# A float32 decoder layer with 32 experts on one core: low weight parts moved to one engine, second raw buffers, a folded norm scale, and clears in another stage

**Trace summary.** How to read it: one execution, slowest core, us unless ns; L and a number is a source line. 1 busy time by engine, 2 the same in 40 slices (tenths; PEclk the granted TensorE clock), 3 DMA queues, 4 the chain that set the end, 5 groups by cost and what they waited for, 6 DMA issues and landing times. The chain is left out here.

```text
span 2619.8 us, 34911 instructions
## 1 busy us (share of the span) xinstructions
PE 2210.0 (84%) x11980; PEld 1892.4 (72%) x11981; DVE 1359.8 (52%) x1537; ACT 1231.2 (47%) x1453; POOL 864.7 (33%) x645
## 2 busy tenths in 40 slices
PE   2699999997799999995999389999999898999900
PEld 2488878886677777774888278888888787888800
DVE  7411222222688888885666654443445545444357
ACT  3211110000688888884333045555656666655433
POOL 4200000000566666661111033333333434342346
PEclk9999999999899999997999579999999999999955
DMA  5344331112533333302333257666577979775776
GB/s 224 105 120 121 112 96 41 40 40 56 167 73 73 73 73 73 73 9 61 121 112 98 111 211 270 240 240 256 212 267 253 327 256 326 263 266 213 275 295 250
DMA packets 177259, 425.30 MB, mean 162 GB/s; under 512 B 10144, under 2 KB 42912, under 8 KB 173088
## 3 DMA queue, kind: packets, MB, share of 16 engines
q1 hardware_dynamic: 151232, 333.50, 38.1%
q0 software_dynamic: 15408, 56.11, 6.5%
q10 hardware_dynamic: 10544, 34.74, 3.4%
HBM read 332.03 MB, written 92.27 MB: 162 GB/s over the span
## 5 line engine op out<-in xcount | busy, mean ns | idle before, releaser
L479 PE MATMUL p_proj_ps<-h_tr,p_w_hi 128*128 128x512 f32 x1536 | 475.9, 391 | 11.6 <-DVE p_w_lo L363 11.6
L1411 DVE TENSOR_TENSOR e_w_lo<-w_raw,e_w_hi 128x2048 fp32r<-128x2048 f32 x128 | 306.8, 2438 | 296.4 <-ACT e_w_hi L1372 296.4
L625 POOL TENSOR_TENSOR a_share<-a_share,a_left 128x512 f32<-128x512 f32 (+2 forms) x320 | 331.8, 1041 | 211.2 <-DVE a_left L690 202.4
L1372 ACT CAST e_w_hi<-w_raw 128x2048 fp32r<-128x2048 f32 x192 | 356.0, 1907 | 92.3 <-PEq L74 54.5
L1346 POOL TENSOR_TENSOR e_w_lo<-w_raw,e_w_hi 128x2048 fp32r<-128x2048 f32 x64 | 300.0, 4708 | 228.4 <-ACT e_w_hi L1372 228.4
L479 PEld LDWEIGHTS p_proj_ps<-h_tr,p_w_hi 128*128 128x128 f32 x1536 | 288.4, 188 | 71.7 <-issue 12.1
L479 PE MATMUL p_proj_ps<-h_tr,p_w_lo 128*128 128x512 f32 x768 | 299.7, 390 | 0.0
L1462 PE MATMUL e_half_ps<-e_w_hi,e_tok_tr 128*128 128x256 f32 x1536 | 280.3, 281 | 0.0
L1462 PE MATMUL e_out_ps<-e_w_hi,e_hid_tr 128*128 128x512 f32 x768 | 264.6, 416 | 0.0
L690 DVE TENSOR_TENSOR_SCAN a_left<-a_keep,a_left,a_zero_ps 128x513 f32<-128x513 f32 x192 | 239.8, 1268 | 26.5 <-ACT a_keep L671 26.5
L1462 PE MATMUL e_gate_ps<-e_w_hi,e_tok_tr 128*128 128x512 f32 x768 | 251.4, 399 | 2.4 <-DVE e_tok_tr L1416 2.4
(11 more groups left out here) (217 smaller groups left out, 3964.6 us busy)
## 6 DMA issues: line engine op xcount, KB each, us to landing
w_raw<-w_gate_in SPq DMA_DIRECT2D x32, 2048.0 KB, 10.3
w_raw<-w_up_in SPq DMA_DIRECT2D x32, 2048.0 KB, 11.4
w_raw<-w_down_in SPq DMA_DIRECT2D x32, 2048.0 KB, 8.9
y_scratch<-e_result ACTq DMA_DIRECT2D x48, 512.0 KB, 7.6
qk_scratch<-p_qk_out SPq DMA_DIRECT2D x32, 512.0 KB, 3.6
p_w_raw<-w_in_in POOLq DMA_DIRECT2D x25, 512.0 KB, 4.8
n_rows<-x_in SPq DMA_DIRECT2D x4, 2048.0 KB, 16.7
h_scratch<-n_rows SPq DMA_DIRECT2D x16, 512.0 KB, 2.6
```

The costliest lines, as they stand in the source:

```text
L479: last = pe.matmul(proj_ps[tg][:], w[parity][:, k, :], h[:, k, tg * BANK:(tg + 1) * BANK], start=n == 0, stop=n == len(terms) - 1)
L625: pool.tensor_tensor(share_now, share_now, left[n % E_BUFS][:, i, after], ALU.mult).then_inc(weighted, 1)
L1372: act.copy(part(hi[w], h), part(raw[w], h)).then_inc(hi_ready[w], 1)
L1411: dve.tensor_tensor(part(lo[w], h), part(raw[w], h), part(hi[w], h).bitcast(F32), ALU.subtract).then_inc(lo_ready[w], 1)
```

**Timings so far.**

| | us |
|---|---|
| median of 3 runs | 2619.28 (2619.24 to 2620.84) |
| the profiled execution | 2621.33, its span 2619.8 |
| low weight parts in the experts, 2048 columns each | VectorE 2.28 (median of 128), GpSimd 4.61 (median of 64) |
| busy in the span: TensorE, VectorE, ScalarE, GpSimd | 2210.0, 1359.8, 1231.2, 864.7 |

**Task.**

```python
def reference(...):
    h = layer_norm(x, ln0_g, ln0_b)
    proj = h @ w_in[l]                                   # 1024 -> 3072
    cb, cc, cx, q, k, v = split(proj)                    # 512 columns each
    conv_out = cb * causal_short_conv(cc * cx, conv_w[l])
    attn_out = stick_breaking_attention(q, k, v)         # 8 heads of 64, causal
    mixed = concatenate([rms_norm(conv_out, g_conv[l]), rms_norm(attn_out, g_attn[l])], axis=-1)
    mix = mixed @ w_out[l]
    h = layer_norm(DEEPNORM_ALPHA * h + mix, ln_mix_g[l], ln_mix_b[l])
    ffn = moe(h, router_w, router_b, w_gate[l], w_up[l], w_down[l])
    return layer_norm(DEEPNORM_ALPHA * h + ffn, ln_ffn_g[l], ln_ffn_b[l])

# moe: each token picks the best of 8 groups, then 2 of the group's 4 experts; rows are
# sorted by expert, padded to blocks of 128, and each block goes through its expert:
#   yb = (silu(xb @ w_gate[e]) * (xb @ w_up[e])) @ w_down[e]
# out = sum over a token's two rows of weight * yb
```

**Change tried.**

- Experts: gate and up have two raw buffers each, one for even and one for odd experts; down keeps one. The loads of gate and up of expert e + 2 are issued when the low part of expert e is made, that of down of expert e + 1 when down's low part of expert e is made. The walk over the experts goes in pairs.
- Experts: VectorE makes all low parts, in quarters of 1024 columns. Within a block its order is the first half of the product, two quarters of gate, the second half of the product, the low parts of the hidden rows, a quarter of gate, the tokens, a quarter of gate, four of up and four of down. GpSimd only gathers. ScalarE loads a function table at the start of the stage.
- Routing: loads the raw weights of the first expert, and gate and up of the second.
- Mixing: the gain is applied within the high part (ScalarE, scale) and the low part (VectorE, multiply and subtract), and the first tile's channels are split before the weights.
- Clears: all 64 blocks of the result buffer are cleared in the attention stage, two after each group of 512 tokens of a head; the clears at the end of the experts' stage are gone.

Hunks that only rename or pass arguments are left out.

```diff
--- before.py
+++ after.py
@@ -573,6 +574,9 @@
         valued = m_.sem("a_valued")
         half_ready, out_ready = m_.sem("a_half_ready"), m_.sem("a_out_ready")
         out_sent = [m_.sem(f"a_out_sent{i}") for i in range(2)]
+        zero_row_ready, y_cleared = m_.sem("a_zero_row_ready"), m_.sem("a_y_cleared")
+        clears = SLOTS // P
+        per_group = -(-clears // (TG * HEADS))
 
         with nc.Block() as block:
 
@@ -599,14 +603,20 @@
                         sp.wait_ge(out_ready, g + 1)
                         sp.dma_start(mixed_dram[row:row + HEAD_DIM, group * BANK:(group + 1) * BANK],
                                      head_out[g % 2][:]).then_inc(out_sent[g % 2], 16)
+
+                        sp.wait_ge(zero_row_ready, 1)
+                        for n in range(per_group * g, min(per_group * (g + 1), clears)):
+                            sp.dma_start(y_dram[n * P:(n + 1) * P, :], zero_row[:]).then_inc(y_cleared, 16)
                     if head + 2 < HEADS:
                         stage_in(head + 2)
                 for b in range(2):
                     sp.wait_ge(out_sent[b], 16 * (TG * HEADS // 2))
+                sp.wait_ge(y_cleared, 16 * clears)
 
             @block.gpsimd
             def _(pool):
                 pool.memset(hidden_f[:], 0.0).then_inc(const_ready, 1)
+                pool.memset(zero_row[:], 0.0).then_inc(zero_row_ready, 1)
                 for i in range(K_BUFS):
                     pool.memset(keep[i][:, :, BANK:], 1.0).then_inc(ones_ready, 1)
                 pool.wait_ge(const_ready, 1)
@@ -890,10 +900,6 @@
                 load_row(act, shift[:], ln_b, params_landed)
                 act.preload_act_table_set("sqrt_and_others")
                 act.wait_ge(const_ready, 3)
-                for k in range(KC):
-                    act.wait_ge(w_gained, k + 1)
-                    act.copy(w_hi[:, k, :], w_raw[:, k, :]).then_inc(w_hi_ready, 1)
-
                 act.sem_inc(squared, 2)
                 act.sem_inc(rms_root, 1)
                 act.sem_inc(tr_copied, 1)
@@ -930,7 +940,13 @@
                     act.copy(logits[:, bass.ds(t, 1), :].rearrange("p t e -> p (t e)"), logit_ps[:, 0:EXPERTS]
                              ).then_inc(logits_copied, 1)
 
-                skewed(act, (0, split), (1, scale_residual), (1, normalise), (2, copy_transpose), (3, copy_logits))
+                split(0, 0, 0)
+                act.wait_ge(row_gain_landed, 16)
+                act.wait_ge(w_landed, 16)
+                for k in range(KC):
+                    act.activation(w_hi[:, k, :], w_raw[:, k, :], ACT.Copy, scale=row_gain[:, k:k + 1]
+                                   ).then_inc(w_hi_ready, 1)
+                skewed(act, (0, split_next), (1, scale_residual), (1, normalise), (2, copy_transpose), (3, copy_logits))
 
             @block.vector
             def _(dve):
@@ -939,16 +955,6 @@
                 dve.sem_inc(conv_added, 1)
                 dve.wait_ge(row_gain_landed, 16)
                 dve.wait_ge(w_landed, 16)
-                for k in range(KC):
-                    dve.tensor_scalar(w_raw[:, k, :], w_raw[:, k, :], row_gain[:, k:k + 1], None, ALU.mult
-                                      ).then_inc(w_gained, 1)
-                    if k:
-                        dve.wait_ge(w_hi_ready, k)
-                        dve.tensor_tensor(w_lo[:, k - 1, :], w_raw[:, k - 1, :], w_hi[:, k - 1, :].bitcast(F32),
-                                          ALU.subtract).then_inc(w_lo_ready, 1)
-                dve.wait_ge(w_hi_ready, KC)
-                dve.tensor_tensor(w_lo[:, KC - 1, :], w_raw[:, KC - 1, :], w_hi[:, KC - 1, :].bitcast(F32),
-                                  ALU.subtract).then_inc(w_lo_ready, 1)
 
                 def split(t, b, use):
                     dve.wait_ge(squared, t + 3)
@@ -985,8 +995,14 @@
                     dve.wait_ge(scaled, t + 1)
                     dve.tensor_tensor(rows[b][:], rows[b][:], gain[:], ALU.mult).then_inc(gained, 1)
 
+                split(0, 0, 0)
+                for k in range(KC):
+                    dve.wait_ge(w_hi_ready, k + 1)
+                    dve.scalar_tensor_tensor(w_lo[:, k, :], w_raw[:, k, :], row_gain[:, k:k + 1],
+                                             w_hi[:, k, :].bitcast(F32), ALU.mult, ALU.subtract
+                                             ).then_inc(w_lo_ready, 1)
                 dve.wait_ge(params_landed, 48)
-                skewed(dve, (0, split), (1, normalise))
+                skewed(dve, (0, split_next), (1, normalise))
 
             @block.tensor
             def _(pe):
@@ -1099,9 +1115,9 @@
             @block.sync
             def _(sp):
                 load_row(sp, bias[:], router_b, bias_landed)
-                for w in range(3):
-                    sp.dma_start(raw[w][:], first_weights[w].rearrange("(k p) n -> p k n", p=P)
-                                 ).then_inc(raw_landed[w], 16)
+                for w, expert in ((0, 0), (1, 0), (2, 0), (0, 1), (1, 1)):
+                    sp.dma_start(raw[w][expert][:], first_weights[w][expert].rearrange("(k p) n -> p k n", p=P)
+                                 ).then_inc(raw_landed[w][expert], 16)
 
             @block.scalar
             def _(act):
@@ -1281,9 +1295,13 @@
         gated_ready, hidden_ready = m.sem("e_gated_ready"), m.sem("e_hidden_ready")
         hid_turned, hid_hi_ready, hid_ready = m.sem("e_hid_turned"), m.sem("e_hid_hi_ready"), m.sem("e_hid_ready")
         down_made, result_ready, result_sent = m.sem("e_down_made"), m.sem("e_result_ready"), m.sem("e_result_sent")
-        zero_ready, y_cleared = m.sem("e_zero_ready"), m.sem("e_y_cleared")
         passed = [m.sem(f"e_passed{i}") for i in range(3)]
         gate, up, down = range(3)
+
+        def quarter(tile, q):
+
+            pieces = tile.shape[1] // 4
+            return tile[:, q * pieces:(q + 1) * pieces, :]
 
         def part(tile, h):
 
@@ -1301,34 +1319,46 @@
                                           "2 SEQ choices in blocks of 128 and a block for each idle expert "
                                           "are 63 blocks at most")
 
-            with engine.Fori(0, EXPERTS - 1) as expert:
+            def of_expert(expert, parity, half):
                 start, more = bounds(expert)
                 with engine.If(more > 0):
                     with engine.Fori(0, more) as k:
-                        slot(within(start + k), expert, None)
-                slot(within(start + more), expert, expert + 1)
+                        slot(within(start + k), expert, None, parity, half)
+                slot(within(start + more), expert, expert + 1, 1 - parity, half + parity)
+
+
+
+            with engine.Fori(0, EXPERTS // 2 - 1) as pair:
+                for parity in range(2):
+                    of_expert(2 * pair + parity, parity, pair)
+            of_expert(EXPERTS - 2, 0, EXPERTS // 2 - 1)
             start, more = bounds(EXPERTS - 1)
             with engine.Fori(0, more + 1) as k:
-                slot(within(start + k), EXPERTS - 1, None)
+                slot(within(start + k), EXPERTS - 1, None, 1, EXPERTS // 2 - 1)
             return start + more + 1
 
         with nc.Block() as block:
 
             @block.sync
             def _(sp):
-                with sp.Fori(0, EXPERTS - 1) as e:
-                    at = sp.snap(e + 1)
-                    for w, source in enumerate((w_gate, w_up, w_down)):
-                        sp.wait_ge(lo_ready[w], 2 * e + 2)
-                        sp.dma_start(raw[w][:], source[bass.ds(at, 1), :, :].rearrange("e (k p) n -> p (e k) n", p=P)
-                                     ).then_inc(raw_landed[w], 16)
-                idle = sp.value_load(idle_blocks[0:1, 0:1], min_val=1, max_val=SLOT_BLOCKS - EXPERTS)
-                sp.wait_ge(zero_ready, 1)
-                with sp.Fori(0, idle) as k:
-                    sp.dma_start(y_dram[bass.ds(sp.snap((SLOT_BLOCKS - 1 - k) * P), P), :], zero[:]
-                                 ).then_inc(y_cleared, 16)
-                sp.wait_ge(y_cleared, 16 * idle)
-                sp.sem_inc(passed[2], 1)
+                def load(w, expert, parity):
+                    sp.dma_start(raw[w][parity][:], (w_gate, w_up, w_down)[w][bass.ds(expert, 1), :, :].rearrange(
+                        "e (k p) n -> p (e k) n", p=P)).then_inc(raw_landed[w][parity], 16)
+
+                def next_of(expert, parity, has_second):
+
+                    for w in (gate, up):
+                        sp.wait_ge(lo_ready[w], 4 * expert + 4)
+                        if has_second:
+                            load(w, sp.snap(expert + 2), parity)
+                    sp.wait_ge(lo_ready[down], 4 * expert + 4)
+                    load(down, sp.snap(expert + 1), 0)
+
+                with sp.Fori(0, EXPERTS // 2 - 1) as pair:
+                    for parity in range(2):
+                        next_of(2 * pair + parity, parity, True)
```

(118 more changed lines are left out.)

**Outcome.** New time over old: 0.9677, so faster.

The kernel takes 2535.64 us (median of 4 runs, 2533.07 to 2537.29) where the kernel before took 2620.06 us beside it: a ratio of 0.9677, 95% interval 0.9664 to 0.9690, so 84.4 us less. The profiled execution has a span of 2534.1 us against 2619.8.

The account below looks back on a forecast made before the run. The prediction took TensorE as the experts' stage's limit, but for 56.8 us of waits on the product. Its sum was 2619.3 - 50 (experts) - 11 (mixing) + 4 (clears) = 2562 us, 8 times in 10 between 2535 and 2592.

Parts of the forecast that it names:

- TensorE is the limit in the experts' stage but for one repeated stall on the gated product: Experts' stage, 1520 to 2500 us: TensorE limits, except that it waits 16 times for VectorE's gated product, 56.8 us in all.
- The stall comes from gate weights that land late, and the second raw buffers and the order with the product first remove it: Experts' stage: late gate weights delay the product; second raw buffers and product first remove the wait, bound 57 us.
- VectorE's 12 quarters are a cost against the gain: Experts' stage: 12 quarters of about 1.2 us per expert on VectorE, some 17.5 us with other work, under TensorE's 20 us.
- The stage gains 50 us: Experts' stage: the gain taken after setting two new costs, VectorE's quarters and the transfers, against the bound of 57 us.
- and some more: Experts' stage: gain beyond the 57 us, because the granted clock dips after stalls; no size given.
- the 19.9 us that I allowed the one-block expert without its wait of 3.46 us: Experts' stage: time of consecutive one-block experts, 23.4 us before, if only the wait's end counted.
- About 360 GB/s is the ceiling, and so an expert with one block, right after another such, takes 20.5 us: Experts' stage transfers: 6.3 MB of weights and 1.05 MB of tokens and results take 20.4 us; experts go from 23.4 to 20.5 us.
- The mixing gains 11 us: Start of the mixing: first channels split first and one VectorE pass gone shorten TensorE's 27.2 us wait; 11 us gained.
- The last two clears cost 4 us: Attention stage: clears lie beside compute, but the last two, 1 MB, end after the last result; 4 us lost.
- The strongest other way: down's single raw buffer arrives late and holds the product back by 5 us or more: Experts' stage: VectorE waits for down's high part, delaying every one-block expert's product; ends at 2640 us; slower given 0.07.

**Why the prediction was right in direction, short in size and wrong on the cause.**

The main cause of the 84 us is that GpSimd no longer makes low weight parts (raw less high). In the kernel before it made those of the down weights. VectorE, whose subtraction for the gate weights started meanwhile, stood still while GpSimd's ran, came late with the gated product, and TensorE waited for it, 56.8 us in 16 times. With second raw buffers for gate and up and VectorE's old halves and order, moving this one low part from GpSimd to VectorE took the kernel from 2612.37 to 2534.89 us, and the wait on the product from 58.3 to 4.9 us.

- *TensorE is the limit in the experts' stage but for one repeated stall on the gated product.* Right. The stall went, from 56.8 to 3.2 us, and the stage became 79.9 us shorter.
- *The stall comes from gate weights that land late, and the second raw buffers and the order with the product first remove it.* This step failed. With the second raw buffers, but GpSimd, halves and order as before, the wait was 58.3 us and the kernel took 2612.37 us; with only VectorE's order put back in the changed kernel it took 2537.35 us. I had both numbers before me, 3.31 us for VectorE's half beside 9.16 us of GpSimd, and read the 3.31 us as a detail. What ended last in that wait was GpSimd: VectorE's half ended 2.16 us after GpSimd's work on down, with late weights and with early ones. Beside GpSimd's halves the buffers gave the experts' stage nothing (963.1 us against 962.8); with GpSimd out of the way, taking them out costs 32 us (2567.62 against 2535.64 us), with 13 waits, 28.7 us in all.
- *VectorE's 12 quarters are a cost against the gain.* Wrong in sign. The quarters take 1218 ns each as forecast, and VectorE stays under TensorE's pace, but the move of down's low part that brings four of them is the gain itself. That the stall went although its cause was misread was luck: the cure stood in the same change and was booked as a cost.
- *The stage gains 50 us.* Measured 79.9 us: this term of the sum was mis-sized, in two ways. The clock: I wrote "and some more" for it and gave it no number. The clock record of the trace has TensorE at half of full speed (1.2 GHz) in 13 stretches, 58.0 us in all, between the first and the last product before, and in none after. At half speed half of that time is lost, 29.0 us; the excess of 86 us over the floor of 18.3 us a block, less the 56.8 us of waits, is 29 us. The same was left out of the 19.9 us that I allowed the one-block expert without its wait of 3.46 us: its 23.4 us also held a half-speed stretch of 3.4 us, which costs 1.7, and 18.3 us are left. The Trainium skill, page "TensorE: Matmul & The Clock Gate", section "Terms", gives the penalty as the throttled time by one less the ratio; the two numbers agree with it here. And the transfers:
- *About 360 GB/s is the ceiling, and so an expert with one block, right after another such, takes 20.5 us.* Too slow. The ceiling was 288 GB/s over the DMA engines' busy share of 0.80. From 2100 to 2300 us the traffic was 306 GB/s at a share of 0.82, about 373 GB/s by the same sum. The intervals between the gate products of consecutive one-block experts were 18.3, 19.8, 18.4 and 19.4 us. They may run ahead of the transfers for a while, as gate and up are fetched an expert early and experts of two blocks give the time back. That this is why they kept ahead was not tested by itself.
- *The mixing gains 11 us.* Right in direction, near in size: from its first memset to the experts' first transpose it gave 8.5 us. From the stage's first memset to the first sum of squares it takes 12.2 us instead of 22.5, and the first product comes 9.0 us sooner (14.4 instead of 23.5 us). No run took the mixing's change out by itself.
- *The last two clears cost 4 us.* The gap from the start of the last attention result on VectorE to the mixing's first memset grew from 4.0 to 6.7 us: 2.7 us. In the profiled pair the attention itself also ended 2.1 us later, but with the same clears it ended up to 2.9 us earlier in other runs.
- *The strongest other way: down's single raw buffer arrives late and holds the product back by 5 us or more.* It didn't come: down's loads take 12.5 us instead of 8.9, and the waits on the product are 3.2 us in all.

The sum by what was measured: 79.9 in the experts' stage, 8.5 in the mixing, 2.7 and 2.1 lost ahead of it, and 2.0 behind the experts' last transpose, for which the forecast had no term, are 85.6 us of the spans' 85.7. The measured 2535.64 us lies 26 us below the 2562 us forecast and 0.6 us above the lower end of the range, 2535 us.

**What to carry to other kernels.**

When an operation of VectorE takes longer than its usual time, lay GpSimd's timeline beside it and compare the ends: an end at a fixed distance behind GpSimd's end (2.15 us here) is a stop. Here earlier data gave the stage nothing (963.1 us against 962.8), quarters with the product first took the kernel only from 2612.37 to 2588.17 us, and moving GpSimd's work took it to 2534.89 us, although VectorE then had more to do. Before giving a second engine half of an elementwise job, ask whether both read two operands from SBUF. A short stall of TensorE is to be priced with the half-speed stretches that come with it: here 29 us came on top of 56.8.

**What the runs showed of the hardware that I had not expected.**

- VectorE's subtraction of two SBUF operands, started while GpSimd's subtraction of two SBUF operands runs, ends 2.15 us after GpSimd's end, whatever the overlap (3.31 us with 1.15 of overlap, 6.28 with 4.14, 6.61 with 4.46). Started the other way about, VectorE keeps its 2.28 us and GpSimd ends 4.46 to 4.50 us after it, where it takes 4.6 us alone. Products with one operand in PSUM kept 0.42 us.
- Against quarters of 1024 columns both engines lose: VectorE took 5.71 us for two quarters (2.35 alone) and GpSimd 10.42 us for four, whose median is 2.41.
- The clock's cost depends much on the stalls: 16 of 3.8 us at most came with 13 half-speed stretches (58.0 us), but 16 of 3.1 us at most with 3 (10.2 us), and 13 of 3.0 us at most with 4 (13.7 us). These are one trace each, and the second is of an execution that was 9 us faster than the three others of its kernel.
